# A stage end with one meeting of the engines, no drain of GpSimd, and semaphores cleared one stage later

**Trace summary.** One profiled execution on the slowest core, in us unless ns is written; L12 is line 12 of the kernel. 1 busy time (PEld: TensorE's weight loads), 2 busy tenths in 40 slices (PEclk: granted clock), 3 DMA queues, 4 the chain that ended last, 5 costly groups with the idle time before them and its releaser, 6 DMA issues. The chain is left out here.

```text
span 4821.8 us, 85396 instructions
## 1 busy us (share of the span) xinstructions
PE 4076.8 (85%) x36072; PEld 3511.8 (73%) x36072; DVE 2184.2 (45%) x3458; ACT 1475.2 (31%) x2536; POOL 618.4 (13%) x797
## 2 busy tenths in 40 slices
PE   6686799999977757667998875799999995859999
PEld 5554588888964446666998765688888894548998
DVE  4354443334635623235444434543336853854444
ACT  2254321212234322223222333421223334633222
POOL 2010100001101333221000101100001112520000
PEclk8888899999988679888999887899999997869999
DMA  4446322222447742104332326422222344633332
GB/s 164 137 146 203 126 62 70 59 61 66 122 156 234 274 109 56 47 18 132 97 92 75 101 83 170 139 62 62 65 61 65 110 133 136 183 124 104 96 92 83
DMA packets 677463, 527.33 MB, mean 109 GB/s; under 512 B 124157, under 2 KB 600609, under 8 KB 677120
## 3 DMA queue, kind: packets, MB, share of 16 engines
q1 hardware_dynamic: 652800, 450.46, 31.1%
q0 software_dynamic: 24320, 71.89, 4.1%
HBM read 440.23 MB, written 82.01 MB: 108 GB/s over the span
## 5 line engine op out<-in xcount | busy, mean ns | idle before, releaser
L87 PE MATMUL acc<-h_hi,w_hi 128*128 128x258 f32 (+2 forms) x4416 | 1394.4, 316 | 46.8 <-DVE w_lo L478 32.6
L89 PE MATMUL acc<-h_hi,w_lo 128*128 128x258 f32 (+2 forms) x4416 | 1390.6, 315 | 0.0
L88 PE MATMUL acc<-h_lo,w_hi 128*128 128x258 f32 (+2 forms) x4416 | 1389.3, 315 | 0.0
L87 PEld LDWEIGHTS acc<-h_hi,w_hi 128*128 128x128 f32 x4416 | 832.6, 189 | 110.0 <-DVE w_lo L478 34.1
L88 PEld LDWEIGHTS acc<-h_lo,w_hi 128*128 128x128 f32 x4416 | 833.3, 189 | 57.8 <-issue 0.5
L89 PEld LDWEIGHTS acc<-h_hi,w_lo 128*128 128x128 f32 x4416 | 832.8, 189 | 56.2
L478 DVE TENSOR_TENSOR w_lo<-staged,w_hi 128x1024 fp32r<-128x1024 f32 (+1 forms) x414 | 486.8, 1215 | 134.8 <-ACT w_hi L356 131.9
L356 ACT CAST w_hi<-staged 128x1024 fp32r<-128x1024 f32 (+1 forms) x414 | 407.2, 1028 | 454.9 <-PE acc L89 362.8
L519 DVE COPY offset<-acc 128x2 f32<-128x2 f32 x276 | 43.7, 158 | 921.8 <-PE acc L89 918.7
L87 PE MATMUL acc<-hidden_hi,w_hi 128*128 128x512 f32 (+1 forms) x1200 | 419.4, 350 | 43.7 <-DVE hidden_lo L613 42.5
L88 PE MATMUL acc<-hidden_lo,w_hi 128*128 128x512 f32 (+1 forms) x1200 | 419.0, 349 | 0.0
(11 more groups left out here) (480 smaller groups left out, 5996.2 us busy)
## 6 DMA issues: line engine op xcount, KB each, us to landing
staged<-in_w_ffn_in SPq DMA_DIRECT2D x88, 512.0 KB, 4.5
staged<-in_ffn_w_in SPq DMA_DIRECT2D x88, 512.0 KB, 4.6
wmod<-in_w_mod SPq DMA_DIRECT2D x8, 3072.0 KB, 11.7
wmod<-in_mod_w SPq DMA_DIRECT2D x8, 3072.0 KB, 13.3
wmod<-in_mod_w SPq DMA_DIRECT2D x16, 1536.0 KB, 10.8
staged<-in_ssd_w_in SPq DMA_DIRECT2D x42, 512.0 KB, 4.7
rows<-acum SPq DMA_DIRECT2D x40, 512.0 KB, 5.6
wmod<-in_w_mod SPq DMA_DIRECT2D x8, 2048.0 KB, 8.2
```

The lines of the kernel that those rows point to most:

```text
L87: nc.tensor.matmul(out, w[0], x[0], start=start, stop=False)
L88: nc.tensor.matmul(out, w[0], x[1], start=False, stop=False)
L89: return nc.tensor.matmul(out, w[1], x[0], start=False, stop=stop)
```

**Timings so far.**

| | us |
|---|---|
| time, median of 3 runs | 4816.31 (4812.94 to 4831.24) |
| profiled execution, span | 4821.8 |
| busy TensorE matmul / VectorE / ScalarE / GpSimd | 4076.8 / 2184.2 / 1475.2 / 618.4 |

**Task.**

```python
def reference(...):
    x = first_block(x, c, ctx, c_ctx, w_mod, ...)       # layers: attention; neighbourhood attention + RWKV
    return second_block(x, c_2, ctx_2, c_ctx_2, ...)    # layers: gated linear attention + gMLP; SSD

def second_block(x, c, ctx, ...):                       # first_block has the same shape
    for i in range(DEPTH):                              # DEPTH = 2
        hx = modulate_2(rms_norm_2(x, norm_g[i, 0]), mx[0], mx[1])
        hc = modulate_2(rms_norm_2(ctx, norm_g[i, 0]), mc[0], mc[1])
        yx, yc = mixer_gla_gmlp(hx, hc, ...) if i % 2 == 0 else mixer_ssd(...)
        x = x + mx[2] * yx
        x = x + mx[5] * swiglu_2(modulate_2(rms_norm_2(x, norm_g[i, 1]), mx[3], mx[4]), ffn_w_in[i], ffn_w_out[i])
        # the same for ctx in the first layer
    return rms_norm_2(x, final_norm_g)
```

**Patch.** A stage now ends with one meeting of the engines. With `waited` (all stages but the two with a tally) GpSimd doesn't drain before it. The stage's semaphores are kept, and GpSimd clears them at the head of the next stage, whose own semaphores were taken before that, so that two sets are in use in turn; the last set is cleared at the program's end.

```diff
 @contextmanager
-def stage(nc, *names):
+def stage(nc, *names, waited=True):

     sems = [nc.alloc_semaphore(f"{n}_{nc.next_id()}") for n in names]
-    with nc.Block() as block:
+    cleared_next(nc)
+    with nc.Block(no_gpsimd_drain=waited) as block:
         yield (block, *sems)
-    nc.clear_and_free_semaphores(sems)
-    nc.all_engine_barrier()
+    ended.append(sems)
+
+
+ended = deque()
+
+
+def cleared_next(nc):
+
+    while len(ended):
+        nc.clear_and_free_semaphores(ended.popleft())
@@ in stream()
-        with stage(nc, *names) as (block, *sems):
+        with stage(nc, *names, waited=tally is None) as (block, *sems):
@@ in build()
+    ended.clear()
...
             ending(nc, xT, tally, ident, norm_out_2, out)
+        cleared_next(nc)
```

More of the change, by code:

```diff
@@ L1 @@
+from collections import deque
 from contextlib import ExitStack, contextmanager
```

**Predicted.** At a stage end all work waits for the last engine, so shortening that shortens the run. Drains 34.2 us plus second meeting and clearing 13.5, less 1 given back, make 46.7 us saved: 4770 us, range 4756 to 4790.

**Effect.** New time over old: 0.9876, so faster.

| | before | after | ratio, 95% interval |
|---|---|---|---|
| first comparison, medians, us | 4814.72 | 4756.55 (4743.47 to 4761.8) | 0.9876 (0.9859 to 0.9893) |
| profiled execution, span, us | 4821.8 | 4760.0 | |

The change made the kernel 58 us faster. Two later comparisons of the same two kernels gave 0.9903 (0.9882 to 0.9924; 4767.73 us, 47 us faster) and 0.9911 (0.9893 to 0.9929; 4771.1 us, 44 us faster). One execution of the kernel before in the last of these was slow (4883.4 us); it is in its median of 4815.4 us, but not in the ratio.

The account below looks back on a forecast made before the run.

Parts of the forecast that it names:

- The main cause: At eleven stage ends GpSimd's drain ends last, after all other engines are through; leaving it out saves 34.2 us together.
- The second meeting and the clearing: At 23 stage ends these cost 0.6 to 0.7 us each, clearing about 0.3; removing them from there saves 13.5 us.
- The drain may come back ahead of the clearing: At the next stage's head it may take GpSimd's 1 to 9 us; at most 2 us given back, 1 us subtracted.
- The reason given for the short drain ahead of the clearing: Before the clearing at a stage end, the drain took 0.1 us because the queue was already drained.
- The strongest rival: Long drains are owed work returning in the next stage and holding up TensorE; most of 34.2 us returns, 4805 us.
- nothing in the matmuls changes: In all stages, the matmuls and their weights stay as they were; no saving or loss was counted.

**Why the prediction had the cause right and its range too narrow.**

The prediction gave 4770 us with a range of 4756 to 4790 us; the first comparison gave 4756.55 us and a ratio that puts the saving at 1.07 to 1.41%, against 0.97% forecast.

**The main cause, right.** The prediction said that GpSimd's drain ended last at eleven stage ends and that its 34.2 us there would go. They went: at these ends the time from the last other engine's drain to the meeting was 73.5 us in sum before and 38.4 to 39.1 us in four traces of the kernel after. At the longest one the engines now meet 0.1 us after GpSimd has done waiting for its stores, where they had met 9.3 us after. How much of this reaches the whole time is less sure: with the drains alone taken out, the kernel was 31.5 us faster in one comparison (4815.4 to 4783.9 us, 16 to 34 us by the ratio's interval) and only 15 us in another (4815.2 to 4800.5 us, 11 to 25 us). The reverse holds: adding a second meeting, whose own drain of GpSimd takes up to 9.2 us, put the time back to 4817.0 us from 4771.1 us.

**The second meeting and the clearing, right in size at the stage heads.** It said 13.5 us. From the meeting to the next stage's first work the 22 heads took 18.4 us in sum before and 4.6 us after, 13.8 us less. With both taken out on top of the drains the kernel was 12.8 us faster (4783.9 to 4771.1 us). With them taken out and the drains kept, the heads were as short (4.7 us), but the kernel stayed at 4817.1 us for 4815.2 us, as the work between took longer. Why it did stays open; the mean granted clock of TensorE over the executions was the same, 0.910 of the full one. The single meeting and the later clearing were never tried one without the other.

**The drain may come back ahead of the clearing, at most 2 us: nothing came back.** The drains ahead of the 55 clearings take 49 to 119 ns. The reason given for the short drain ahead of the clearing, that the queue was already drained, was wrong: with GpSimd's drain left out and the clearing kept at the stage's end, it took 55 to 129 ns too, 112 undrained transfers or not. The strongest rival, that the drain is owed and is paid in the next stage, is refuted for the change as made: in the kernel after, the only drains of GpSimd outside the clearings are those of the two stages that sum the squares for a norm, and they take what they took before (1715 and 1385 ns, 1708 and 1364 before), with nothing of the earlier stages added. It is true of a meeting: a drain inside one, with no clearing ahead of it, is paid in full.

**The step that failed is "nothing in the matmuls changes", a term put at nothing as if their time couldn't move.** The first comparison's saving was 11.5 us above the forecast of 46.7 us. In its trace the stage ends and heads gave 48.9 us, close to the sum, and the work between them took 12.7 us less, 4716.5 for 4729.2 us. Most of that is in two stages whose ends the change hardly touches: the RWKV chunks took 437.5 for 451.3 us (2.0 us forecast) and the SSD groups 210.7 for 219.3 us (0.6 us forecast). In the chunks the same 11328 matmuls took 295.9 for 307.0 us at a granted clock of 0.91 for 0.86. But three more traces of the same kernel had the work at 4741.0, 4722.9 and 4729.2 us, the chunks at 445.9, 433.4 and 436.8 us and the SSD groups at 216.2, 218.2 and 219.5 us. So the work's time moves by 24.5 us in one and the same kernel, its mean over the four traces (4727.4 us) is what it was in the one trace before, and the groups' gain isn't the change's. The chunks are the one stage where something may be left: they took 451.3 us before and 455.7 us in the kernel with one meeting and all drains, and at most 447.5 us in the eight traces of kernels that lack the drains at most stage ends and have no second meeting that pays them. How much of that the change makes, and by what way, isn't settled.

**The range.** It reached 14 us below the forecast, where the medians of one kernel in three comparisons were 4756.6, 4767.7 and 4771.1 us. The sum was a good centre (47 and 44 us in the later two), and the first comparison lay at its lower edge.

**What to carry to other kernels.**

Look at stage ends for the engine whose drain ends last, with the time from the last wait to the meeting. If GpSimd issues many transfers and has waited for them, its drain cost about 0.082 us a transfer here and could be left out. Look also for a drain inside every meeting: with the drain left out of the stage's end but a second meeting behind it, and no clearing between the two, nothing was gained here. Where stages run at a mean granted clock well under 1, allow some 15 us in 4800 either way beside the sum, and take a second trace of the same kernel before reading a cause into a stage's length. Add up what the change touches (here the ends and the heads of the stages) apart from the work, as the first repeats within 1 us and the second doesn't.

**What the runs showed of the hardware.**

- GpSimd's drain took 82 to 87 ns for each transfer that it had issued in the stage (10 to 112 transfers), though its stores had landed. Ten transfers of 384 KB gave 87 ns each, 65 of 128 to 768 KB gave 83 ns, so their size doesn't show. An estimate from the eleven drains is 54 ns and 81.6 ns a transfer, which meets each of them within 9 ns.
- Not every drain of GpSimd takes that time. The one directly ahead of a clearing took 0.1 us and the one behind the clearing 0.04 us in the median, with up to 112 transfers not drained; in a meeting without a clearing ahead it took 9195 ns. Why the clearing's own drain is short isn't shown.
- One stage, the RWKV readout, took either 32.0 to 33.4 us at a granted clock of 0.66 to 0.71, or 35.6 to 36.5 us at 0.55, in all traces of all kernels here; both occurred with the kernel after, and both with the kernel that lacks the drains alone. Its instructions are the same.
- The kernel before and the one with a single meeting and the drains kept had the same mean granted clock (0.910) and the same time, though the second spent 13.7 us less at the stage heads: time saved at the boundaries of stages doesn't have to reach the whole.
